# S5 transfers and powers inside the latent sample attention, and the S5 input matrix on GpSimd beside VectorE's output matrix

**Profiler page.** One profiled execution on the slowest core, in us unless ns is written; L12 is line 12 of the kernel. 1 busy time (PEld: TensorE's weight loads), 2 busy tenths in 40 slices (PEclk: granted clock), 3 DMA queues, 4 the chain that ended last, 5 costly groups with the idle time before them and its releaser, 6 DMA issues. The chain is left out here.

```text
span 2804.3 us, 72576 instructions
## 1 busy us (share of the span) xinstructions
PE 2394.0 (85%) x27446; PEld 1593.5 (57%) x27446; DVE 1241.4 (44%) x3427; ACT 798.1 (28%) x1660; POOL 160.4 (6%) x312
## 2 busy tenths in 40 slices
PE   6999888889999455998999965666989999999998
PEld 3556455556666253444545665655666666666644
DVE  2122254545455492211101034545666667677634
ACT  1011244433333221001111000003655555555500
POOL 0000000001111010000000000000111111111000
PEclk9999999989999767998999967889999999999999
DMA  5000200047777505116010558874254343433132
GB/s 189 26 18 14 74 1 1 1 142 231 222 220 216 73 15 161 45 56 232 35 54 27 146 177 269 269 221 115 87 166 114 117 130 108 123 115 107 65 120 81
DMA packets 313030, 321.39 MB, mean 115 GB/s; under 512 B 72571, under 2 KB 290091, under 8 KB 312364
## 3 DMA queue, kind: packets, MB, share of 16 engines
q1 hardware_dynamic: 252172, 257.01, 30.4%
q10 hardware_dynamic: 60512, 59.73, 7.1%
HBM read 289.59 MB, written 30.27 MB: 114 GB/s over the span
## 5 line engine op out<-in xcount | busy, mean ns | idle before, releaser
L2253 PE MATMUL bank<-cm_room 64*64 64x80 f32 (+1 forms) x6656 | 156.8, 258 | 86.8 <-issue 74.5
L2253 PEld LDWEIGHTS bank<-cm_room 64*64 64x64 f32 x6656 | 147.4, 157 | 95.2 <-issue 90.7
L2055 PE MATMUL bank<-cm_room 128*128 128x512 f32 (+1 forms) x512 | 200.1, 552 | 0.0
L321 PE MATMUL bank<-ev_hT,ev_w 128*128 128x384 f32 (+1 forms) x576 | 177.9, 469 | 6.1 <-ACT zaT L258 6.1
L2346 DVE COPY cm_room<-cm_room 128x512 f32<-128x512 f32 x256 | 120.5, 596 | 121.1 <-DMA cm_room<-cache_nsa_kv 69.0
L2677 PEld LDWEIGHTS bank<-va,np_pT 128*64 128x64 f32 x4224 | 133.0, 139 | 64.5 <-issue 61.0
L967 PE MATMUL bank<-ident,ms_pg 128*128 128x128 f32 x1024 | 131.1, 281 | 31.0 <-DMA ms_pg<-cache_mla 23.6
L2654 PE MATMUL bank<-kT,np_q 64*128 64x512 f32 (+3 forms) x768 | 147.2, 500 | 10.9 <-DMA np_q<-qT_scratch 9.1
L2055 PEld LDWEIGHTS bank<-cm_room 128*128 128x128 f32 x512 | 97.5, 191 | 99.4 <-issue 90.6
L321 PEld LDWEIGHTS bank<-ev_hT,ev_w 128*128 128x128 f32 x576 | 110.5, 194 | 66.7 <-ACT zaT L258 6.5
L2677 PE MATMUL bank<-va,np_pT 128*64 128x65 f32 x4224 | 146.3, 226 | 0.1
(11 more groups left out here) (531 smaller groups left out, 3969.9 us busy)
## 6 DMA issues: line engine op xcount, KB each, us to landing
pages_room<-cache_nsa_kv SPq DMA_DIRECT2D x512, 128.0 KB, 2.3
ms_pg<-cache_mla SPq DMA_DIRECT2D x388, 144.0 KB, 2.8
cm_room<-cache_nsa_kv ACTq DMA_DIRECT2D x272, 128.0 KB, 3.8
cm_room<-cache_nsa_kv SPq DMA_DIRECT2D x240, 128.0 KB, 3.9
ms_pg<-cache_mla ACTq DMA_DIRECT2D x124, 144.0 KB, 2.9
ev_w<-w_in_even SPq DMA_DIRECT2D x8, 768.0 KB, 11.2
cm_room<-w_in_odd SPq DMA_DIRECT2D x24, 256.0 KB, 6.4
ev_x<-x_prompt SPq DMA_DIRECT2D x8, 512.0 KB, 7.2
```

Of the source, the lines that this page charges most:

```text
L321: t = nc.tensor.matmul(bank[:, f, :widths[x3]], w[:, k, col:col + P], hT[:, x3 % 2, k, :widths[x3]], start=k == 0, stop=k == KD - 1)
L2055: t = nc.tensor.matmul(bank[:n, f, 0:hi - lo], hT[:, i // 3 % 2, k, at:at + n], wt[:, k, lo:hi], start=k == 0, stop=k == KD - 1)
L2253: t = nc.tensor.matmul(out(blk)[kind * HD:(kind + 1) * HD], phi[blk * BLK:(blk + 1) * BLK, kind, x, :], rows(kind, blk, x), start=x == 0, ...
```

**Old kernel.**

| what | us |
|---|---|
| time, median of 3 runs | 2812.53 (2803.53 to 2821.51) |
| time of the profiled execution | 2806.16 |
| its span | 2804.3 |
| TensorE busy between 720 and 800 us (sample attention) | 77.80 of 80, DMA share 0.76 |
| VectorE, ScalarE and GpSimd busy in the same 80 us | 42.62, 27.56, 9.14 |
| transfers of lambda and step, issued by SyncE | 915.66 to 930.59 |
| transfers of B, issued behind them | 930.63 to 942.49 |
| last of the six instructions of the output matrix ends | 994.12 |
| last eviction of the kernel within the chunk, on ScalarE | 1005.35 |
| last square of a sine, on ScalarE | 1011.32 |
| six products of the input matrix on VectorE | 1000.65 to 1015.71, 2.29 each where nothing else ran |
| a GpSimd product of 128 x 128 | 0.45 |
| last chunk state of the scan (VectorE) | 1066.41 |

**Computes.**

```python
def s5_scan(u, h0, lam_re, lam_im, log_dt, b_re, b_im, c_re, c_im, d_skip):
    ...
    lam = lax.complex(lam_re.astype(f32), lam_im.astype(f32))
    dt = jnp.exp(log_dt.astype(f32))[:, None]
    lam_dt = lam * dt
    lam_bar = jnp.exp(lam_dt)
    b_bar = ((lam_bar - 1.0) / lam)[:, :, None] * lax.complex(b_re.astype(f32), b_im.astype(f32))
    bu = jnp.einsum('gnp,btgp->btgn', b_bar, uf.astype(jnp.complex64))
    a = jnp.broadcast_to(lam_bar, bu.shape)
    _, h = lax.associative_scan(_linear_combine, (a, bu), axis=1)
    ...
    y = jnp.einsum('gpn,btgn->btgp', c, h).real + d_skip.astype(f32) * uf
```

**Patch.** The transfers of S5's parameters are no longer issued behind the last page, but in 23 portions, one after each step of the sample attention from its fifth on. What VectorE and ScalarE computed first in S5 (exponentials, sines, powers, `bb`) is moved into two generators, of which the sample attention runs one portion per step, VectorE from step 20 of 32, ScalarE in steps 19 to 21. Their tiles live in the outer function. In S5 the input matrix moves from VectorE to the head of GpSimd's work, with `binT` as room for its two partial products; ScalarE copies the turned powers (`pr`) first.

```diff
+def s5_powers_act(nc, act, f):
+    A, S, w, rot = nc.scalar, f["S"], f["w"], f["rot"]
+    act.wait_ge(f["s_lam"], 16 * 6)
+    A.activation(w[:, 0], f["ldt"][:], ACT.Exp).then_inc(S["act"], 1)
+    yield
+    act.wait_ge(S["arg"], 1)
+    A.activation(w[:, 2], w[:, 1], ACT.Exp).then_inc(S["act"], 1)
+    yield
+    act.wait_ge(S["arg"], 2)
+    A.activation(rot[:, 1], w[:, 4], ACT.Sin).then_inc(S["act"], 1)
+    A.activation(w[:, 5], w[:, 4], ACT.Sin, scale=0.5).then_inc(S["act"], 1)
+    yield
...
+def s5_powers(nc, dve, f):
...
+    dve.wait_ge(S["act"], 4)
+    link(V.tensor_tensor(w[:, 6], w[:, 5], w[:, 5], ALU.mult))
+    link(V.tensor_scalar(rot[:, 0], w[:, 6], -2.0, 1.0, ALU.mult, ALU.add))
+    for i in range(2):
+        link(V.tensor_tensor(pw[:, i, 1], rot[:, i], w[:, 2], ALU.mult))
+    n = 1
+    while n < CH:
+        cmul(pw[:, 0, n + 1:2 * n + 1], pw[:, 1, n + 1:2 * n + 1], pw[:, 0, 1:n + 1], pw[:, 1, 1:n + 1],
...
+        n *= 2
+        yield
...
+    S5_AT = NN - 12
...
-                s5_loads(sp)
+                    if m >= NSG:
+                        next(later, None)
+                for _ in later:
+                    pass
...
+                    if S5_AT - 1 <= m <= S5_AT + 1:
+                        next(powers)
...
                 for m in steps:
                     b, h = divmod(m, NSG)
+                    if m >= S5_AT:
+                        next(powers, None)
...
             def _(pool):
                 G = nc.gpsimd
                 link = Chain(pool, S["po"])
+                pool.wait_ge(S["pr"], 2 * CH)
+                bx = [bb[:, i].unsqueeze(2).broadcast_to((P, NPAIR, CH, SC)) for i in range(2)]
+                px = [pr[:, i].rearrange("p j k -> p k j").unsqueeze(3).broadcast_to((P, NPAIR, CH, SC)) for i in range(2)]
+                x4 = [xb[:, i].rearrange("p k (j q) -> p k j q", j=CH) for i in range(2)]
+                g1, g2 = (binT[:, i].rearrange("p k (j q) -> p k j q", j=CH) for i in range(2))
+                link(G.tensor_tensor(g1, bx[0], px[0], ALU.mult))
+                link(G.tensor_tensor(g2, bx[1], px[1], ALU.mult))
+                link(G.tensor_tensor(x4[0], g1, g2, ALU.subtract))
+                link(G.tensor_tensor(g1, bx[0], px[1], ALU.mult))
+                link(G.tensor_tensor(g2, bx[1], px[0], ALU.mult))
+                G.tensor_tensor(x4[1], g1, g2, ALU.add).then_inc(S["xb"], 1)
...
-                dve.wait_ge(S["pr"], 2 * CH)
...
-                link(V.tensor_tensor(t1[:, :, 0:CH, :], bx[0], px[0], ALU.mult))
-                link(V.tensor_tensor(t2[:, :, 0:CH, :], bx[1], px[1], ALU.mult))
-                link(V.tensor_tensor(x4[0], t1[:, :, 0:CH, :], t2[:, :, 0:CH, :], ALU.subtract))
-                link(V.tensor_tensor(t1[:, :, 0:CH, :], bx[0], px[1], ALU.mult))
-                link(V.tensor_tensor(t2[:, :, 0:CH, :], bx[1], px[0], ALU.mult))
-                V.tensor_tensor(x4[1], t1[:, :, 0:CH, :], t2[:, :, 0:CH, :], ALU.add).then_inc(S["xb"], 1)
```

More of the change, by code:

```diff
@@ new lines, in s5_powers, with cmul @@
+def s5_powers(nc, dve, f):
+    V, S = nc.vector, f["S"]
+    link = Chain(dve, S["dv"])
+    lam, b_in, w, rot, pw, bb, e8 = (f[k] for k in ("lam", "b", "w", "rot", "pw", "bb", "e8"))
+    u = [f["tmp"][:, i] for i in range(2)]
+    def cmul(o_re, o_im, a_re, a_im, b_re, b_im, u1, u2):
+        link(V.tensor_tensor(u1, a_re, b_re, ALU.mult))
+        link(V.tensor_tensor(u2, a_im, b_im, ALU.mult))
+        link(V.tensor_tensor(o_re, u1, u2, ALU.subtract))
+        link(V.tensor_tensor(u1, a_re, b_im, ALU.mult))
+        link(V.tensor_tensor(u2, a_im, b_re, ALU.mult))
+        link(V.tensor_tensor(o_im, u1, u2, ALU.add))
+    dve.wait_ge(S["act"], 1)
+    V.tensor_tensor(w[:, 1], lam[:, 0], w[:, 0], ALU.mult).then_inc(S["arg"], 1)
+    turn = 6.283185307179586
+    hi = 6.28125
+    magic = 12582912.0
+    link(V.tensor_tensor(w[:, 3], lam[:, 1], w[:, 0], ALU.mult))
+    link(V.tensor_scalar(w[:, 6], w[:, 3], 1.0 / turn, None, ALU.mult))
+    link(V.tensor_scalar(w[:, 6], w[:, 6], magic, magic, ALU.add, ALU.subtract))
+    link(V.scalar_tensor_tensor(out=w[:, 3], in0=w[:, 6], scalar=-hi, in1=w[:, 3], op0=ALU.mult, op1=ALU.add))
+    link(V.scalar_tensor_tensor(out=w[:, 3], in0=w[:, 6], scalar=-(turn - hi), in1=w[:, 3], op0=ALU.mult, op1=ALU.add))
+    V.tensor_scalar(w[:, 4], w[:, 3], 3.1415925, -3.1415925, ALU.min, ALU.max).then_inc(S["arg"], 1)
+    yield
+    dve.wait_ge(S["arg"], 2)
+    link(V.tensor_scalar(e8[:, 0], w[:, 4], 1.0 / turn, None, ALU.mult))
+    link(V.tensor_scalar(e8[:, 0], e8[:, 0], 192.0, 192.0, ALU.add, ALU.subtract))
+    link(V.scalar_tensor_tensor(out=e8[:, 1], in0=e8[:, 0], scalar=-hi, in1=w[:, 4], op0=ALU.mult, op1=ALU.add))
+    link(V.scalar_tensor_tensor(out=e8[:, 1], in0=e8[:, 0], scalar=-(turn - hi), in1=e8[:, 1], op0=ALU.mult, op1=ALU.add))
+    link(V.tensor_scalar(e8[:, 0], e8[:, 0], float(CH), None, ALU.mult))
+    link(V.tensor_scalar(e8[:, 2], e8[:, 0], magic, magic, ALU.add, ALU.subtract))
+    link(V.tensor_tensor(e8[:, 0], e8[:, 0], e8[:, 2], ALU.subtract))
+    link(V.scalar_tensor_tensor(out=e8[:, 3], in0=e8[:, 1], scalar=CH / turn, in1=e8[:, 0], op0=ALU.mult, op1=ALU.add))
+    yield
+    link(V.tensor_tensor(w[:, 9], lam[:, 0], lam[:, 0], ALU.mult))
+    link(V.tensor_tensor(w[:, 6], lam[:, 1], lam[:, 1], ALU.mult))
+    link(V.tensor_tensor(w[:, 9], w[:, 9], w[:, 6], ALU.add))
+    link(V.reciprocal(w[:, 7], w[:, 9]))
+    link(V.tensor_tensor(w[:, 9], lam[:, 0], w[:, 7], ALU.mult))
+    link(V.scalar_tensor_tensor(out=w[:, 10], in0=lam[:, 1], scalar=-1.0, in1=w[:, 7], op0=ALU.mult, op1=ALU.mult))
+    link(V.memset(pw[:, 0, 0], 1.0))
+    link(V.memset(pw[:, 1, 0], 0.0))
+    yield
+    dve.wait_ge(S["act"], 4)
[6 more added lines that the diff above has]
+        cmul(pw[:, 0, n + 1:2 * n + 1], pw[:, 1, n + 1:2 * n + 1], pw[:, 0, 1:n + 1], pw[:, 1, 1:n + 1],
+             pw[:, 0, n:n + 1].broadcast_to((P, n, NPAIR)), pw[:, 1, n:n + 1].broadcast_to((P, n, NPAIR)),
+             u[0][:, 0:n * NPAIR].rearrange("p (n k) -> p n k", n=n), u[1][:, 0:n * NPAIR].rearrange("p (n k) -> p n k", n=n))
+        n *= 2
+        yield
+    link(V.tensor_scalar(w[:, 8], pw[:, 0, 1], -1.0, None, ALU.add))
+    cmul(w[:, 0], w[:, 1], w[:, 8], pw[:, 1, 1], w[:, 9], w[:, 10], u[0][:, 0:NPAIR], u[1][:, 0:NPAIR])
+    yield
+    fr = [w[:, i].unsqueeze(2).broadcast_to((P, NPAIR, SC)) for i in range(2)]
+    dve.wait_ge(f["s_b"], 16 * 4)
+    cmul(bb[:, 0], bb[:, 1], b_in[:, 0], b_in[:, 1], fr[0], fr[1],
+         u[0].rearrange("p (k q) -> p k q", q=SC), u[1].rearrange("p (k q) -> p k q", q=SC))
+    yield
@@ L817, in mla_sample @@
     AHEAD = 2
+    S5_AT = NN - 12
+    s5f = dict(f)
     with ExitStack() as ctx:
@@ L853, in mla_sample @@
         wv = sb("ms_wv", [P, 2, MW])
+        s5f["tmp"] = sb("ms_s5_tmp", [P, 2, NPAIR * SC])
         s_w = cleared(nc, ctx, "ms_s_w")
@@ L928, in s5_loads @@
                                  a[key][0, 2 * k:2 * k + 2].rearrange("r p n -> p r n")).then_inc(f["s_c"], 16)
+                    if k % 2:
+                        yield
             sp.dma_start(f["steps"][:], a["c_steps"].partition_broadcast(P)).then_inc(f["s_c"], 16)
             sp.dma_start(f["d"][:], a["s5_d"][0].rearrange("g p -> p g"), allow_slow_non_contiguous=True).then_inc(f["s_c"], 16)
+            yield
         with nc.Block() as block:
@@ L942, in _ @@
                 new_rows(0)
+                later = s5_loads(sp)
                 for m in range(1, NN):
@@ L1138, in _ @@
                     late(m)
+                powers = s5_powers_act(nc, act, s5f)
                 for m in steps:
@@ L1245, in _ @@
                 dve.wait_ge(s_w, 32)
+                powers = s5_powers(nc, dve, s5f)
                 for m in steps:
                     b, h = divmod(m, NSG)
+                    if m >= S5_AT:
+                        next(powers, None)
                     if h == 2 and has(b + 1):
@@ L1269, in _ @@
                         tail_turned(b - 1)
+                for _ in powers:
+                    pass
                 f = ring.full(dve, S, "oa")
@@ L1280, in s5_run @@
     LO = P - DT * SC
-    lam, ldt, b_in, c_in, dskip, steps = (f[k] for k in ("lam", "ldt", "b", "c", "d", "steps"))
+    c_in, dskip, steps, w, pw, bb, e8 = (f[k] for k in ("c", "d", "steps", "w", "pw", "bb", "e8"))
     with ExitStack() as ctx:
@@ L1289, in s5_run @@
         toep = sb("s5_toep", [P, SG, P])
[L1290 to L1293, removed]
         t1 = sb("s5_t1", [P, NPAIR, CH + 1, SC])
@@ L1298, in s5_run @@
         e = sb("s5_e", [P, 2, NPAIR, NCH])
-        e8 = sb("s5_e8", [P, 4, NPAIR])
         decay1 = sb("s5_decay", [P, HK, NCH])
@@ L1324, in s5_run @@
         st_p = dd[:].rearrange("q g p -> q (g p)")[:, 0:2 * P].rearrange("q (n c) -> q n c", c=2)
```

(34 more changed lines are left out.)

**Forecast.** The prediction took TensorE to limit the sample attention (77.80 of 80 us busy) and a VectorE chain to bound S5; 12 + 3 - 5 = 10 us gained gave 2802 us, range 2781 to 2817.

**Effect.** New time over old: 1.0069, so slower.

The changed kernel takes 2830.6 us, median of 8 runs (2825.07 to 2843.61), the kernel before 2812.86 us (2803.47 to 2821.51): a ratio of 1.0069, interval 1.0052 to 1.0086. It is slower by 18 us.

The account below looks back on a forecast made before the run.

Parts of the forecast that it names:

- +12 at the meeting of the stages: Between sample attention and S5: SyncE's S5 transfers, issued until 12.3 us after the attention's last copy, disappear there: minus 12 us.
- +3 inside S5: In S5, with powers moved out and input matrix on GpSimd, the scan starts at 59 us instead of 62.4: minus 3 us.
- -5 in the sample attention: Sample attention: lambda, step and B loads between page loads, powers in VectorE's gaps, two ScalarE table loads; TensorE loses perhaps 5 us.
- take turns by whole instructions: In S5, VectorE and GpSimd do not run side by side; output matrix ends at about 38.5 us, where 18 were possible.
- strongest way to the other side: Tiny transfers hold up the attention's page loads for 15 us and each GpSimd product in S5 takes 5 us: 2818 us.

**Why the prediction was wrong.**

The prediction was 2802 us, a gain of 10 us made of +12 at the meeting of the stages, +3 inside S5 and -5 in the sample attention, with a range of 2781 to 2817 us. Measured were 2830.6 us, a loss of 18.

**What S5 gains by starting sooner: right.** SyncE's transfers of S5's parameters no longer stand behind the attention; S5 starts 3.1 us behind its last copy instead of 15.3, a gain of 12.2 us where 12 were forecast.

**What S5 gains inside: right in the mechanism, with some luck in the number.** VectorE and GpSimd were said to take turns by whole instructions, some 3.5 us for a GpSimd product of 2048 elements, so that the scan would start 59 us behind S5's start; it starts 58.9 us behind it. Two errors cancel there. The output matrix was to end at 38.5 us and ended at 35.8, as VectorE's first product ran before GpSimd's and only five waits, not six, stood in it; the rest up to the scan was to take 20.6 us and took 23.1, with GpSimd's sixth product in the way of VectorE's next instruction as well (5.41 us; its like took 1.23 us afterwards). S5 with its entry became 16.4 us shorter; with the input matrix put back on VectorE it was 28.0 us shorter than before and the scan started after 48.2 us. So the powers' move and the earlier start gave 28 us, and the move to GpSimd took 11.6 of them back. The Trainium skill ("GPSIMD Engine Reference", Specifications) says that GpSimd shares its SBUF interfaces with VectorE and that VectorE instructions with two SBUF inputs contend with it; the trace agrees, with 6.1 us for a VectorE product that alone takes 2.56 us.

**What the attention pays: this step failed.** "TensorE loses perhaps 5 us" was the term; it measured 43.5 us (366.4 us before, 409.9 us after; 404.1 us in a second trace of the same attention code). This is the main cause of the slowdown, and it is the transfers: with nothing moved but the transfers, the attention took 408.6 us and the kernel was slower by 0.8%; with the whole change but no transfer between page loads, it took 366.7 us and the kernel was 0.5% faster than before. The powers, which the step charged as well, cost nothing that shows: that last run has them all inside the attention.

Two things were misread, and each is worth about half. First, TensorE was taken for the only limit, as it was busy for 77.8 of 80 us. SyncE, whose work the busy times do not count, had a full step as well: 4.0 us of reading page numbers and 6.0 to 6.4 us of issuing twelve pages, where three of the four steps of a sample took 9.2 to 10.1 us on TensorE. It waited for a page buffer five times in the whole attention, 8.2 us, and that was all its slack. The step of the prediction named the transfers of lambda, step and B alone; the 32 transfers of C, which went between the page loads as well, it put at nothing without a reason. Two of them in each step took 0.9 us of SyncE's time, its step became 12.3 us, and TensorE followed: putting C's transfers behind the last page again took 21 us off the attention. That SyncE's time is enough, without more bytes, shows in a run that added to the kernel before only one unused read of a page number per step, about 0.55 us: the attention grew by 20.6 us, some 15 us of reads and as much of page issues that became longer, less the 8 us that SyncE had waited before.

Second, the transfers of lambda, step and B (with the small one of D), 22 us. The prediction had seen that they are slow, and it had the effect as its strongest way to the other side, at 15 us, but priced its likeliest case at 5. Three such transfers of 12 KB together kept the DMA engines near nothing for 11 us, and the pages behind them did not move. The DMA was free for a quarter of its time on average, and the lost time was not made good: with these transfers between the page loads and C behind the last page, the attention was 388.9 us long. Issued by ScalarE instead, all the transfers cost 25 us of attention instead of 42, and 24 page issues of SyncE, where the tiny elements went, took 32.0 us instead of 16.5: the tiny ones hurt whoever issues them.

The range failed with the same term: it held no case in which the transfers' own issue time, 27 us for lambda, step and B alone in the kernel before, went in full onto the attention. The prediction's strongest case on the slow side was also added up too low: 12 us gained at the meeting, 15 lost in the attention and, with six GpSimd products of 5 us instead of 3.5, 6 lost inside S5 come to some 2821 us and not 2818, and either figure lies above the range's end of 2817.

What stays open: twelve page issues took 6.1 us on average in steps 11 to 26 of the kernel before and 6.7 to 7.1 us in every other run, even in those that had no transfer of S5 in the steps. In the two runs with no such transfer (none between the page loads; one more read) the extra time sits in a single issue of most steps, 0.7 to 1.6 us long where the others take some 0.33. From step 5 on each of these 39 long issues began within 0.8 us of the start of a 16 KB fetch of instructions, and 65 of the 603 short ones did. The kernel before has as many fetches, 27 over these steps as in either run, but only 6 of its page issues were that long. That is a coincidence in time; no run shows it to be the cause. Nor does any run separate TensorE's lower granted clock from its waits. In the changed kernel SyncE never waited for TensorE, so the slower matmuls are more likely a consequence of the late pages than a second cause.

**What to carry to other kernels.**

Before work is put into the steps of a stage, write down the step time of every engine in it, the issuing ones too: their reads and issues stand in no busy time, and the waits of the DMA queue show the slack (five waits, 8.2 us together, in 366 us meant next to none). Charge every transfer that goes into the steps, the small ones too: 0.9 us of issuing per step, over 16 steps, cost 21 us here. Transfers with single elements of four bytes belong where nothing waits behind them, at whatever engine; issued in the stage before, they left the attention as long as it had been. That GpSimd stands idle is not enough to give it work of VectorE: here turns by whole instructions made six VectorE products of 2.56 us last 34 us, and the move cost 11.6 us.

**What the hardware showed that was not expected.**

Three transfers of 1024 four-byte elements each (4 KB each) held the transfer of pages at 0 to 16 GB/s for 11 us, in a stage that moved 225 GB/s before, and the twelve page issues behind them took 12.29 us instead of 6.3. One of the three made most of it: the step sizes, read for 64 partitions each, landed 13.7 us behind their issue, at about 105 elements per us, where lambda's landed after 3.5 and 4.1 us. With the same transfers on ScalarE's queue SyncE's page issues were held up as well.

One register read of about 0.55 us per step on SyncE, with no transfer, cost the attention 20.6 us in 28 steps, in a stage where TensorE was busy for 97% of the time (77.8 of 80 us); that is more than the 15 us of the reads, as the page issues became longer too.
